# One expert in the first gather, later stores of zeros, row codes on GpSimd, gates in the last pass: a two-layer decoder trunk with eight experts

## What was changed

- `first_gather` selects the tokens of expert 0 alone (128 columns, not 256), and the reads of its results by ScalarE and VectorE halve in width.
- Expert 1's tokens come by an indirect transfer like the later ones. After it the order is: expert 1 alone, 2 and 3 as a pair, 4 alone, 5 alone, 6 and 7 as a pair. A single one is turned by 8 transposes in `turn_one`, a pair by 16 as before.
- The four stores of zeros, and the load of the final norm's row into the same buffer, stand behind GpSimd's second `rsqrt` of layer 0.
- The row codes are computed by GpSimd as soon as the choices are known, not by VectorE in the second step.
- The gates are computed in expert 6's last steps, not in the second step; VectorE's read of `last_quad` stands ahead of its first splits of gathered rows.

```diff
-            return ps[:, FIRST_GATHER[k], at:at + S]
+            return ps[:, FIRST_GATHER[k], at:at + P]
+
+        def one_turned(k):
+            return ps[:, ONE_GATHER[k // 4], k % 4 * P:(k % 4 + 1) * P]
...
# GpSimd
             link(pool.memset(w_row[:], 0.0))
-            for i in range(2 * T):
-                last = pool.dma_start(y_by_choice[i * P:(i + 1) * P, :], w_row[:])
-                last.then_inc(s_rows, 16)
...
             for l in range(L):
                 rsqrt(2 * l)
                 pool.dma_start(conv_row[:], conv_w[l].unsqueeze(0).partition_broadcast(P)).then_inc(s_conv, 16)
+                rsqrt(2 * l + 1)
                 if l == 0:
+                    for i in range(2 * T):
+                        pool.dma_start(y_by_choice[i * P:(i + 1) * P, :], w_row[:]).then_inc(s_rows, 16)
                     pool.wait_ge(s_rows, 64)
                     pool.dma_start(w_row[:], final_norm_w.unsqueeze(0).partition_broadcast(P)).then_inc(s_wrow, 16)
-                rsqrt(2 * l + 1)
...
+            pool.wait_ge(s_chosen, 1)
+            for i in range(2):
+                for t in range(T):
+                    pool.tensor_scalar(row_code[:, t, i * E:(i + 1) * E], second[:, t, :], float(S),
+                                       token_no[:, t:t + 1], ALU.mult, ALU.add)
+            for t in range(T):
+                last = pool.tensor_scalar(row_code[:, t, 2 * E:2 * E + 2], second[:, t, 0:2], 0.0,
+                                          token_no[:, t:t + 1], ALU.mult, ALU.add)
+            last.then_inc(s_code, 1)
+
             for t in range(T):
                 pool.wait_ge(s_token32, t + 1)
                 pool.dma_start(token_rows[t * P:(t + 1) * P, :], xn[:, t, :]).then_inc(s_got, 16)
             pool.wait_ge(s_got, 16 * T)
+            pool.wait_ge(s_token_at, 1)
+            pool.indirect_dma_start(fetched[:, 1, :], None, token_rows[:],
+                                    bass.IndirectOffsetOnAxis(ap=token_at[1][:], axis=0)).then_inc(s_got, 16)
...
# ScalarE (VectorE's first_gathered_lo and one_lo likewise)
-                    act.mul(xT_hi[:, k, :], first_gathered(k), norm_col(5, k)).then_inc(s_xhi0, 1)
+                    act.mul(xT_hi[:, k, 0:P], first_gathered(k), norm_col(5, k)).then_inc(s_xhi0, 1)
+
+            def one_hi(m, slot, x, g):
+                act.wait_ge(s_one, 2 * m + g + 1)
+                for k in range(4 * g, 4 * g + 4):
+                    last = act.mul(x_slots[slot][0][:, k, x * P:(x + 1) * P], one_turned(k), norm_col(5, k))
+                last.then_inc(s_one_hi, 1)
...
# VectorE
             dve.memset(count[:], 0.0).then_inc(s_route, 1)
+            dve.wait_ge(s_route, 1)
+            last_quad = dve.value_load(last_quad_i[0:1, 0:1], min_val=1, max_val=3)
             first_gathered_lo()
...
-                row_codes()
                 hidden_product(STEPS + 1, moe_unit(3, 0))
+                next_gates(0)
                 row_numbers(0, 0)
-                next_gates(0)
-                all_gates()
+                token_numbers(0)
...
                         split_lo(dve, moe_unit(6, j))
-                        if not (last and i == QUAD - 2):
-                            build_pick(q + 1)
+                        if last:
+                            all_gates()
                         split_lo(dve, moe_unit(7, j))
                     else:
-                        gather_step(j, q + 1, (i // 2 + 1) % 2)
+                        one_step(j, 2 * n + (i == 3), 0, int(i == 0))
                     j = j + 1
                     if not ends:
                         step(j)
-                        next_gates(j)
+                        split_lo(dve, moe_unit(6, j))
+                        if i % 2 == 0 and not (last and i == QUAD - 2):
+                            build_pick(q + 1)
+                        split_lo(dve, moe_unit(7, j))
...
             first_two_steps()
-            last_quad = dve.value_load(last_quad_i[0:1, 0:1], min_val=1, max_val=3)
...
# TensorE
                             mm = pe.matmul(first_gathered(k), tokens[:, t, k * P:(k + 1) * P],
-                                           pick[:, t, :, :].rearrange("p x s -> p (x s)"),
+                                           pick[:, t, 0, :],
...
+            def turn_one(q, x):
+
+                pe.wait_ge(s_got, 32 * q + 48)
+                for g in range(2):
+                    for k in range(4 * g, 4 * g + 4):
+                        mm = pe.transpose(one_turned(k), fetched[:, x, k * P:(k + 1) * P], ident[:])
+                    mm.then_inc(s_one, 1)
...
-                    if i % 2 == 0:
+                    if i == 0:
+                        full_step(j, i, q, 1)
+                    elif i == 1:
+                        if last:
+                            pe.wait_ge(s_pickT, 1)
+                        gather_step(j, q + 1, i)
+                    elif i == 2:
                         full_step(j, i)
                     elif ends:
                         last_full_step(j, i)
                     else:
-                        if last:
-                            pe.wait_ge(s_pickT, 1)
-                        gather_step(j, q + 1, i)
+                        full_step(j, i, q + 1, 0)
```

More of the change, by code:

```diff
@@ L46 @@
 FIRST_GATHER = (0, 1, 3, 4, 5, 5, 6, 6)
+ONE_GATHER = (3, 6)
 QUAD = 4
@@ L266, in trunk @@
         s_token32, s_got = sem("token_rows_scaled"), sem("token_rows_moved")
+        s_one, s_one_hi, s_one_lo = sem("one_expert_turned"), sem("one_expert_hi"), sem("one_expert_lo")
         s_token_at, s_fetch_awaited = sem("token_numbers_ready"), sem("fetch_awaited")
@@ L532, in fetch_rows @@
             def fetch_rows(q):
-                pool.wait_ge(s_token_at, 2 * q)
+                pool.wait_ge(s_token_at, 2 * q + 1)
                 pool.tensor_tensor(waited[:, 2:3], spare_row[:], spare_row[:], ALU.add).then_inc(s_fetch_awaited, 1)
@@ L804, in first_gathered_hi, with one_step @@
                     act.wait_ge(s_gath0, k + 1 if k < 4 else k // 2 * 2 + 2)
-                    act.mul(xT_hi[:, k, :], first_gathered(k), norm_col(5, k)).then_inc(s_xhi0, 1)
+                    act.mul(xT_hi[:, k, 0:P], first_gathered(k), norm_col(5, k)).then_inc(s_xhi0, 1)
[4 more added lines that the diff above has]
+                last.then_inc(s_one_hi, 1)
+            def one_step(j, m, slot, x):
+                split_hi(act, moe_unit(2, j))
+                split_hi(act, moe_unit(3, j))
+                gate_silu(STEPS + 1 + j, moe_unit(1, j))
+                one_hi(m, slot, x, 0)
+                split_hi(act, moe_unit(4, j))
+                hidden_turned_hi(j)
+                one_hi(m, slot, x, 1)
+                split_hi(act, moe_unit(5, j))
+                next_gates(j)
             def gathered_hi(q, slot, groups):
                 for i in groups:
-                    act.wait_ge(s_gath, 4 * (q - 1) + i + 1)
+                    act.wait_ge(s_gath, 2 * (q - 1) + i + 1)
                     for k in (2 * i, 2 * i + 1):
@@ L915, in quad @@
                     j = step_of(e, STEPS - 1)
-                    if i % 2 == 0:
+                    if i == 0:
+                        one_step(j, 2 * n, 0, 1)
+                    elif i == 1:
+                        gather_step(j, q + 1, 1)
+                    elif i == 2:
                         step(j)
@@ L919, in quad @@
                     elif not ends:
-                        gather_step(j, q + 1, (i // 2 + 1) % 2)
+                        one_step(j, 2 * n + 1, 0, 0)
                     else:
@@ L1274, in first_gathered_lo, with one_lo @@
                     dve.wait_ge(s_xhi0, k + 1 if k < 4 else k // 2 * 2 + 2)
-                    dve.scalar_tensor_tensor(xT_lo[:, k, :], first_gathered(k), norm_col(5, k), xT_hi[:, k, :].bitcast(F32),
-                                             ALU.mult, ALU.subtract).then_inc(s_xlo0, 1)
+                    dve.scalar_tensor_tensor(xT_lo[:, k, 0:P], first_gathered(k), norm_col(5, k),
+                                             xT_hi[:, k, 0:P].bitcast(F32), ALU.mult, ALU.subtract).then_inc(s_xlo0, 1)
+            def one_lo(m, slot, x, g):
+                dve.wait_ge(s_one_hi, 2 * m + g + 1)
+                cols = slice(x * P, (x + 1) * P)
+                for k in range(4 * g, 4 * g + 4):
+                    last = dve.scalar_tensor_tensor(x_slots[slot][1][:, k, cols], one_turned(k), norm_col(5, k),
+                                                    x_slots[slot][0][:, k, cols].bitcast(F32), ALU.mult, ALU.subtract)
+                last.then_inc(s_one_lo, 1)
             def gathered_lo(q, slot, groups):
@@ L1280, in gathered_lo @@
                 for i in groups:
-                    dve.wait_ge(s_xhi, 4 * (q - 1) + i + 1)
+                    dve.wait_ge(s_xhi, 2 * (q - 1) + i + 1)
                     for k in (2 * i, 2 * i + 1):
@@ L1311, in all_gates @@
                 dve.tensor_copy(gate[:, :, E:2 * E], gate[:, :, 0:E])
[L1313 to L1321, removed]
```

(56 more changed lines are left out.)

## What the kernel has to compute

```python
def rms_norm(x, w):
    var = jnp.mean(x * x, axis=-1, keepdims=True)
    return x * lax.rsqrt(var + 1e-5) * w

def swiglu(h, w_gate, w_up, w_down):
    return (jax.nn.silu(h @ w_gate) * (h @ w_up)) @ w_down

def moe_swiglu(h, router_w, w_gate, w_up, w_down):
    logits = h @ router_w                              # (256, 8)
    top_logits, top_idx = lax.top_k(logits, 2)
    gates = jax.nn.softmax(top_logits, axis=-1)
    # the tokens of each expert, in blocks of 128 rows, go through that expert:
    #   ys = swiglu(rows, w_gate[e], w_up[e], w_down[e]) * gate of the row
    # (w_gate[e], w_up[e]: 1024 x 3584, w_down[e]: 3584 x 1024)
    # and are added back to their tokens

for l in range(2):
    h = rms_norm(x, attn_norm_w[l])
    x = x + hybrid_mixer(h, cos, sin, w_in[l], attn_sinks[l], conv_w[l], head_norm_w[l], w_out[l])
    h = rms_norm(x, ffn_norm_w[l])
    x = x + (swiglu(h, *dense_weights) if l == 0 else moe_swiglu(h, router_w[0], *expert_weights))
out = rms_norm(x, final_norm_w)
```

## Baseline

| what | value |
|---|---|
| median of three runs | 1415.74 us (1413.45 to 1416.92) |
| profiled execution, its own time / its span | 1413.52 us / 1411.8 us |
| busy: TensorE / VectorE / ScalarE / GpSimd | 99% / 80% / 67% / 5% |
| chain of waits that ended last, TensorE's share | 92% |
| data moved, mean rate | 440.69 MB, 312 GB/s |
| rate in the first 1/40 of the span (35.3 us), second, third | 353, 249, 101 GB/s |
| stretch 520 to 660 us: TensorE busy / VectorE busy / ScalarE busy | 140.00 / 123.85 / 104.92 us of 140 |
| same stretch: busy share of the DMA engines, rate | 1.03, 382 GB/s |
| stretch 440 to 450 us: TensorE busy, granted clock | 8.93 us of 10, 0.83 |
| stretch 35 to 40 us: TensorE busy, granted clock | 5.00 us of 5, 0.69 |

### Profiler output for the unedited kernel

The page is one execution under the profiler, slowest core; times in us unless marked ns, Lnnn a source line. Parts: engine busy times, 40 slices in busy tenths (PEclk is TensorE's granted clock), DMA queues, the critical chain, the costliest instruction groups (busy, mean ns, idle before and its releaser), DMA issues.

```text
span 1411.8 us, 18484 instructions
## 1 busy us (share of the span) xinstructions
PE 1391.0 (99%) x6534; PEld 1153.7 (82%) x6537; DVE 1127.1 (80%) x873; ACT 940.8 (67%) x799; POOL 71.7 (5%) x111
## 2 busy tenths in 40 slices
PE   8999999999999999999999999999999999999997
PEld 6888888888888788888888888888888888888886
DVE  5886445455687888888988988898888898888897
ACT  5745443435556777777877777777777777777775
POOL 3001000001000000110000020000002000000000
PEclk9999999999999999999999999999999999999999
DMA  9736555555524999999999999999999999999993
GB/s 353 249 101 211 198 179 178 182 199 177 179 91 172 350 370 377 374 395 392 357 389 373 377 388 394 378 359 388 376 377 390 393 361 375 383 375 377 400 394 150
DMA packets 188565, 440.69 MB, mean 312 GB/s; under 512 B 8496, under 2 KB 10592, under 8 KB 188512
## 3 DMA queue, kind: packets, MB, share of 16 engines
q1 hardware_dynamic: 184704, 425.79, 82.9%
q0 software_dynamic: 3712, 14.16, 2.5%
q10 hardware_dynamic: 96, 0.02, 0.0%
HBM read 432.08 MB, written 7.86 MB: 312 GB/s over the span
## 4 chain that ended last, share of the span: by engine, by line
PE 92%; DVE 3%; DMA 2%; ACT 1%; SPq 1%; issue 1%; DVEq 0%; POOL 0%; ACTq 0%; POOLq 0%
PE ps L1507 29%; PE ps L1509 29%; PE ps L1508 29%; PE ps L1783 2%; DMA raw<-in_w_in 1%; DVE lo L317 1%; DMA raw<-in_moe_w_gate 1%; PE ps L1677 1%; PE ps L1527 1%; ACT hi L312 1%; PE ps L1790 0%; PE ps L1655 0%; PE ps L1666 0%; PE ps L1874 0%; PE ps L1858 0%
## 5 line engine op out<-in xcount | busy, mean ns | idle before, releaser
L317 DVE TENSOR_TENSOR lo<-raw,hi 128x2048 fp32r<-128x2048 f32 x401 | 913.1, 2289 | 225.9 <-ACT hi L312 223.5
L312 ACT CAST hi<-raw 128x2048 fp32r<-128x2048 f32 x401 | 768.7, 1917 | 306.1 <-PE ps L1509 291.5
L1507 PE MATMUL ps<-hi,xT_hi 128*128 128x512 f32 (+1 forms) x896 | 351.2, 392 | 5.4 <-issue 4.0
L1509 PE MATMUL ps<-hi,xT_lo 128*128 128x512 f32 (+1 forms) x896 | 346.5, 387 | 0.0
L1508 PE MATMUL ps<-lo,xT_hi 128*128 128x512 f32 (+1 forms) x896 | 345.9, 386 | 0.0
L1507 PE MATMUL ps<-hi,hT_hi 128*128 128x512 f32 x536 | 209.1, 390 | 0.0
L1509 PE MATMUL ps<-hi,hT_lo 128*128 128x512 f32 x536 | 208.6, 389 | 0.0
L1508 PE MATMUL ps<-lo,hT_hi 128*128 128x512 f32 x536 | 208.6, 389 | 0.0
L1507 PEld LDWEIGHTS ps<-hi,xT_hi 128*128 128x128 f32 x896 | 168.7, 188 | 39.2 <-issue 5.1
L1509 PEld LDWEIGHTS ps<-hi,xT_lo 128*128 128x128 f32 x896 | 168.6, 188 | 34.6
L1508 PEld LDWEIGHTS ps<-lo,xT_hi 128*128 128x128 f32 x896 | 169.0, 189 | 32.5
(11 more groups left out here) (267 smaller groups left out, 731.4 us busy)
## 6 DMA issues: line engine op xcount, KB each, us to landing
raw<-in_moe_w_gate SPq DMA_DIRECT2D x112, 1024.0 KB, 7.5
raw<-in_moe_w_up SPq DMA_DIRECT2D x112, 1024.0 KB, 8.1
raw<-in_moe_w_down SPq DMA_DIRECT2D x112, 1024.0 KB, 7.4
raw<-in_w_in SPq DMA_DIRECT2D x16, 1024.0 KB, 6.9
raw<-in_dense_w_gate SPq DMA_DIRECT2D x14, 1024.0 KB, 5.1
raw<-in_dense_w_up SPq DMA_DIRECT2D x14, 1024.0 KB, 5.1
raw<-in_dense_w_down SPq DMA_DIRECT2D x14, 1024.0 KB, 4.7
raw<-in_w_out SPq DMA_DIRECT2D x8, 1024.0 KB, 5.9
```

The lines of the kernel that those rows point to most:

```text
L312: act.copy(hi[s % SPLIT][:], raw[s % RAW][:]).then_inc(s_hi, 1)
L317: dve.tensor_tensor(lo[s % SPLIT][:], raw[s % RAW][:], hi[s % SPLIT][:].bitcast(F32), ALU.subtract).then_inc(s_lo, 1)
L1507: pe.matmul(out_ap, a_hi, b_hi, start=start, stop=False, **kw)
L1509: return pe.matmul(out_ap, a_lo, b_hi, start=False, stop=stop, **kw)
```

## Forecast, written ahead of the run

TensorE was taken to bound the steady expert stage, with gaps to win at the start and first expert. Terms -5.0 - 1.4 - 3.0 + 1.0 = -8.4 us gave 1407.3 us, 8 in 10 between 1403.5 and 1412.

## On the chip

Change in run time: -0.21%.

The kernel after takes 1410.74 us, median of 19 runs (1409.76 to 1412.67), against 1413.78 us (1411.0 to 1416.92) for the kernel before in as many runs beside it. The ratio is 0.9979, 95% interval 0.9972 to 0.9986: 3.0 us faster, where 8.4 were forecast.

What follows compares the result with a forecast made beforehand.

Steps and rivals of the forecast that it cites:

- the first gather: Layer 0's token selection for expert 0: 128 columns instead of 256 save 1.0 us, half-width splitting 0.4 us; -1.4 us together.
- The start: Kernel's beginning: without zero stores and norm row, w_in lands earlier; TensorE's 4.0 us gap and 1 us slow matmuls go, -5.0 us.
- The rival: Expert stage: full DMA engines make the earlier TensorE wait for weights, giving back everything plus 2.4 us, 1418 us; no separate chance.
- the halved split: After expert 0's token selection: the first split, at half width, was to save 0.4 us.
- The first steps: First expert's steps: moving row codes, gates and a register load ends TensorE waits of 2.3 and 1.1 us, -3.0 us.
- The eight added transposes: Turning rows of singly fetched experts: eight more transposes on TensorE, at 6.2 us for 48, cost +1.0 us.

## Afterwards

### Why the prediction was right in direction and wrong in size

The forecast was 8.4 us faster, to 1407.3 us; the kernel took 1410.7, 3.0 us or 0.21% faster, an outcome that had a chance of 0.12. The removed waits went as argued. Two terms failed, the first gather above all: with its products 128 columns wide, not 256, TensorE stayed at its low clock for 13.6 us where it had been 3.4, and 3.3 us were lost where 1.4 were to be won. That the time lies inside the range of 1403.5 to 1412 us is in part luck: the sum started from 1415.74 us, the median of three runs, which is 2.0 us above that of 19 runs. The wins and losses below are how far ahead of the kernel before TensorE starts the same transposes of a hidden block, in one profiled execution of each.

**The start, forecast -5.0 us.** Zeros stored beside the first weights were said to delay a w_in unit and to cost a 4.0 us gap of TensorE and 1 us of slow matmuls. In the profile TensorE is 5.6 us ahead after it, and the unit is split at 21.6 us instead of 30.6. With the stores moved and nothing else of the change, TensorE was 5.9 us ahead after the start, and the kernel 4.7 us faster than before by the ratio (interval 3.0 to 6.5; 3.6 by the medians). The term was right, within what one execution tells: with the stores put back at the start and the rest of the change kept, TensorE was still 1.15 us ahead there. The rival, that the expert stage's full DMA engines take back an earlier TensorE, did not happen: TensorE was busy 40.00 of 40 us between 480 and 520 us at 395 GB/s, where it had been busy 38.89 at 370, and no wait of TensorE's for a weight transfer shows in that stage.

**The first gather, forecast -1.4 us. This is the step that failed, and the main cause of the miss.** The gather is a product with a selection matrix, made 128 columns wide instead of 256. The term took the narrower matmuls for cheaper (-1.0 us), and the halved split behind them too (-0.4), and it took the clock for given. The profile shows 3.3 us lost instead: 1.4 in the gather, 1.9 in the matmuls of 512 columns behind it. TensorE's granted clock was at its low level (0.50, 1.2 GHz) for 13.6 us instead of 3.4, from the router's products through the gather to the first expert's matmuls. With nothing but the gather's products made 256 columns wide again, the kernel took 1408.55 us, 2.2 us less than the kernel after by the medians and 4.6 by the ratios to the kernel before (0.9946, interval 0.9928 to 0.9964, against 0.9979). Each of its 6 runs was faster and had a higher mean clock (0.995 to 0.997) than each of the 19 of the kernel after (0.993 or 0.994). In its profiled execution, one of its two fastest, the clock was low for 3.4 us. With narrow products the low stretch was 13.6 us in the kernel after, 10.2 us with the zeros stored at the start again, and 10.2 us in two more kernels with the narrow gather; with the wide one it was 3.4 us in the kernel before, 3.4 with only the products wide, and 6.8 with only the zeros moved. Each is one execution, so the lengths are less sure than their order. The earlier start has a smaller share: with the zeros moved and the gather left wide, 0.9 us were lost in the stretch. And there was little to win: at the low clock 11 matmuls are seen in 2 us whether they have 128 columns or 256, so in these rows width costs nothing at that level. Nor did the halved split show: from ScalarE's first read to the first matmul of 512 columns it is 1.14 us in the kernel before and 1.25 in the kernel after. The wait for VectorE's second half of the tokens, which the term reckoned with, shows in no trace.

The Trainium skill, TensorE: Matmul & The Clock Gate, under "What's actually happening", puts it as "the default state is throttled, and activity releases the throttle". The traces agree as to the wide gather, in which the clock rose. They differ as to the narrow one, which filled its 5.6 us to the first read with back-to-back matmuls, and the clock stayed at 0.50. Why width makes the difference is open: six matmuls of 512 columns in bfloat16, put between the narrow ones, left the low stretch at 13.6 us and cost 2.3 us by the ratios, 1.9 by the medians.

**The first steps, forecast -3.0 us.** Computing the row codes on GpSimd, the gates at the end and the register load in a gap was to end two waits of TensorE. The profile shows 3.9 us won. The wait for row codes had been 2.3 us and the next one 1.1; both are gone. The other 0.5 us stays unexplained. The term was right and somewhat small.

**The eight added transposes, forecast +1.0 us.** An expert whose rows are fetched alone is turned by 8 transposes, a pair by 16. The term counted TensorE's transposes and missed two things. Experts 1 and 5 are each turned in a step of their own, so there are two added single turns with work on three engines, and one pair became a single one; and the price of a single turn is not the transposes. Each of the two cost 1.5 us, and the halved pair gave 0.4 back: 2.6 us in all. With six of every eight transposes for a single expert left out the kernel took 1410.70 us, the same as with all, and TensorE's weight loads waited longer for VectorE's splits instead (1.6 us around the turn of expert 1, where it had been 0.8). That points to VectorE and ScalarE, whose eight extra instructions each in such a step make the splits late; VectorE was already busy 124 of 140 us in the expert stage of the kernel before. No run left these instructions out, so this cause is argued and not shown. Setting the split of the transposed hidden block ahead of those instructions won nothing: 1412.63 us, with 2.1 us lost around each of the two added turns.

**The end.** Nothing was forecast for the gates in expert 6 and the end; the profile has 0.3 us lost at the gates and 0.4 after them. The second is within what the profiled runs of these kernels differ there (0.2 to 1.1 us), and I take no cause for it.

In sum, by the profile: -5.6 + 3.3 - 3.9 + 2.6 + 0.7 = -2.9 us, against 3.0 us measured.

### What to carry to other kernels

Before you halve the width of a burst of matmuls, look at the granted clock there: if it is low, the burst may be what brings it back, and a narrower one can leave the next microseconds at half speed. Cost an added piece of work on every engine that it touches and by the one with the least slack in that step, not by the engine that bounds the kernel as a whole. When waits vanish and the time doesn't follow, line up one repeated instruction of the bounding engine in both traces; the lead, stretch by stretch, tells which term was given back. Then look at the mean clock of every run, as the profiled one can be the better case.

### What the runs showed of the hardware that I had not expected

- A TensorE busy without a gap, with 32 matmuls of 128 columns, stayed at the low clock for the gather's whole length; with the same 32 matmuls at 256 columns, started at the same place, the clock rose 0.7 us after their start in one kernel and 4.4 us after it in another (with only the stores of zeros moved).
- The clock also fell while TensorE was busy: in the kernel after at 433.6 us, behind 24 of the router's products, 8 columns wide, with TensorE busy 2.00 of 2 us.
- At the low clock matmuls of 128 and of 256 columns came equally often, 11 in 2 us, each with its own weight load (the loads busy 2.00 of 2 us).
- The same wait of 2.3 us for row codes was followed by a fall of the clock with only the stores of zeros moved (0.78 in the 5 us around it) and by none in the kernel before (1.00). The run times go with the mean granted clock: of 27 runs of the kernel before, the fastest had 1409.35 us at 0.997 and the slowest 1418.51 at 0.991.
